# Depthwise convolution of the state space stage: fewer taps on TensorE, two on VectorE, and two pieces of work moved

## The edit

The taps 0, 1 and 3 stay on TensorE. The middle tap (2) is multiplied and added in VectorE's eviction of the "d" block, which was a copy. Tap 4 is a second VectorE instruction (`last_tap`) that works in place on `acc`, with both tensor inputs in SBUF, and the SiLU waits for it. `xcv` gets a second buffer, so ScalarE's copy of a "c" block waits for the last tap of the unit two before it instead of the tap matmuls of the unit before it. `dgw` has three diagonals instead of five and is written in two instructions. Apart from the convolution, TensorE's second `state_product` of a slot comes behind the slot's outputs and score, and ScalarE's Ln and Exp of `rin` come at the head of the slot's other work.

```diff
@@ -903,7 +903,8 @@
             El = [sb("El%d" % i, [80, 2, 2, 256], BF16, ph) for i in range(2)]
             wc = [sb("wc%d" % i, [128, 8, 128], BF16, ph) for i in range(3)]
             wz = sb("wz", [128, 8, 256], BF16, ph)
-            dgw = [sb("dgw%d" % i, [128, 5, 128], BF16, ph) for i in range(2)]
+            dgw = [sb("dgw%d" % i, [128, 3, 128], BF16, ph) for i in range(2)]
+            xcv2 = sb("xcv2", [128, 2310], BF16, ph)
             sz = [sb("sz%d" % i, [128, 2, 512], BF16, ph) for i in range(2)]
             onesb = sb("onesb", [128, 128], BF16, ph)
             epsc = sb("epsc", [128, 1], F32, ph)
@@ -914,7 +915,8 @@
             Sst = [big[i][:, 0:16, :] for i in range(2)]
             acc = [wide[i][:, 0:2306] for i in range(2)]
             cout = narrow[0][:, 0:NTOK]
-            xcv = narrow[1][:, 0:2310]
+            xcv = [narrow[1][:, 0:2310], xcv2[:]]
+            TAPS_PE = (0, 1, 3)
 
             SLOTS = range(-32, 136)
             NCH, NPAIR = 128, 64
@@ -1140,8 +1142,8 @@
                             pe.wait_ge(*ct.at("Dhi", "conv", u))
                         pe.wait_ge(*ct.at("tap0", u, b))
                         for c0, c1, q0 in conv_parts(u, b):
-                            for k in range(5):
-                                ins = pe.matmul(ps[:, c0:c1], lhsT=dgw[u % 2][:, k, :], rhs=xcv[:, q0 + k - 2:q0 + k - 2 + c1 - c0], start=(k == 0), stop=(k == 4))
+                            for j, k in enumerate(TAPS_PE):
+                                ins = pe.matmul(ps[:, c0:c1], lhsT=dgw[u % 2][:, j, :], rhs=xcv[u % 2][:, q0 + k - 2:q0 + k - 2 + c1 - c0], start=(j == 0), stop=(j == 2))
                         ins.then_inc(*ct.step("proj", *x))
                         return
                     if x[0] == "c":
@@ -1175,12 +1177,12 @@
                         inter(n + 1)
                     for x in todo[0:before_outputs(n)]:
                         project(x)
-                    for g, s in steps_in(n)[1:2]:
-                        state_product(g, s)
                     if 0 <= n < NCH:
                         outputs(n)
                     if 0 <= n + 2 < NCH:
                         score(n + 2)
+                    for g, s in steps_in(n)[1:2]:
+                        state_product(g, s)
                     for x in todo[before_outputs(n):]:
                         project(x)
 
@@ -1201,19 +1203,27 @@
                 def keep_projection(x):
                     u, b = x[1:]
                     act.wait_ge(*ct.at("proj", *x))
-                    act.wait_ge(*(ct.at("proj", "d", u - 1, 4) if u >= 1 else ct.at("mhalf", "xcv")))
+                    act.wait_ge(*(ct.at("tap", u - 2, 4, 5) if u >= 2 else ct.at("mhalf", "xcv")))
                     w = 512 if b < 4 else 256
-                    src, dst = ring_bank(x)[:, 0:w], xcv[:, 4 + 512 * b:4 + 512 * b + w]
+                    src, dst = ring_bank(x)[:, 0:w], xcv[u % 2][:, 4 + 512 * b:4 + 512 * b + w]
                     if b == 0 and u % 4 == 3:
-                        src, dst = src[:, 256:512], xcv[:, 260:516]
+                        src, dst = src[:, 256:512], xcv[u % 2][:, 260:516]
                     elif b == 0:
                         src = src.rearrange("p (s t) -> p s t", s=2)
-                        dst = xcv[:, 2:518].rearrange("p (s t) -> p s t", s=2)[:, :, 0:256]
+                        dst = xcv[u % 2][:, 2:518].rearrange("p (s t) -> p s t", s=2)[:, :, 0:256]
                     act.activation(out=dst, in_=src, func=AF.Copy).then_inc(*ct.step("tap0", u, b))
 
                 for n in SLOTS:
                     if 0 <= n + 3 < NCH:
                         decays(n + 3)
+                    p = pair_ended(n, 5)
+                    if p is not None:
+                        act.wait_ge(*ct.at("ssum", p))
+                        if p >= 2:
+                            act.wait_ge(*ct.at("yo", p - 2))
+                        act.activation(out=rin[p % 2][:], in_=ring_bank(("s", p))[:, 0:256], func=AF.Ln, scale=1.0 / 256.0, bias=epsc[:, 0:1]).then_inc(*ct.step("lnb", p))
+                        act.wait_ge(*ct.at("lnb", p))
+                        act.activation(out=rin[p % 2][:], in_=rin[p % 2][:], func=AF.Exp, scale=-0.5).then_inc(*ct.step("rin", p))
                     todo = [x for x in blocks_in(n) if x[0] in "cz"]
                     for x in todo[0:1]:
                         if x[0] == "c":
@@ -1226,14 +1236,6 @@
                         if p >= 2:
                             act.wait_ge(*ct.at("ssum", p - 2))
                         act.activation(out=sq[p % 2][:], in_=e2[p % 3][:], func=AF.Square).then_inc(*ct.step("sq", p))
-                    p = pair_ended(n, 5)
-                    if p is not None:
-                        act.wait_ge(*ct.at("ssum", p))
-                        if p >= 2:
-                            act.wait_ge(*ct.at("yo", p - 2))
-                        act.activation(out=rin[p % 2][:], in_=ring_bank(("s", p))[:, 0:256], func=AF.Ln, scale=1.0 / 256.0, bias=epsc[:, 0:1]).then_inc(*ct.step("lnb", p))
-                        act.wait_ge(*ct.at("lnb", p))
-                        act.activation(out=rin[p % 2][:], in_=rin[p % 2][:], func=AF.Exp, scale=-0.5).then_inc(*ct.step("rin", p))
                     for x in todo[1:2]:
                         if x[0] == "c":
                             keep_projection(x)
@@ -1241,7 +1243,7 @@
                         u = (n + 29) // 4
                         if 0 <= u < 32:
                             for h in range(2):
-                                act.wait_ge(*ct.at("tap", u, 4 if h else 0, 4))
+                                act.wait_ge(*ct.at("tap", u, 4 if h else 0, 5))
                                 if u > 0:
                                     act.wait_ge(*ct.landed("cst", u - 1, h))
                                 c0, c1 = (510, NTOK) if h else (256 if u % 4 == 3 else 0, 510)
@@ -1290,16 +1292,29 @@
                     if u >= 2:
                         dve.wait_ge(*ct.at("proj", "d", u - 2, 4))
                     wk = vecs[:, V_CONVW:V_CONVW + 160].rearrange("p (k c) -> p k c", c=32)[:, :, chan(u):chan(u) + 1]
-                    dve.tensor_tensor(out=dgw[u % 2][:], in0=identb[:].unsqueeze(1).broadcast_to([128, 5, 128]), in1=wk.broadcast_to([128, 5, 128]),
-                                      op=ALU.mult).then_inc(*ct.step("Dhi", "conv", u))
+                    for j, w in ((0, 2), (2, 1)):
+                        ins = dve.tensor_tensor(out=dgw[u % 2][:, j:j + w, :], in0=identb[:].unsqueeze(1).broadcast_to([128, w, 128]),
+                                                in1=wk[:, TAPS_PE[j]:TAPS_PE[j] + w].broadcast_to([128, w, 128]), op=ALU.mult)
+                    ins.then_inc(*ct.step("Dhi", "conv", u))
 
                 def keep_conv(u, b):
                     dve.wait_ge(*ct.at("proj", "d", u, b))
                     if u >= 2:
                         dve.wait_ge(*ct.at("csilu", u - 2, 0 if b == 0 else 1))
-                    c0 = 256 if b == 0 and u % 4 == 3 else 0
-                    c1 = (510, 512, 512, 512, 258)[b]
-                    dve.tensor_copy(out=acc[u % 2][:, 512 * b + c0:512 * b + c1], in_=ring_bank(("d", u, b))[:, c0:c1]).then_inc(*ct.step("tap", u, b, 4))
+                    ps, wcol = ring_bank(("d", u, b)), V_CONVW + 64 + chan(u)
+                    for c0, c1, q0 in conv_parts(u, b):
+                        ins = dve.scalar_tensor_tensor(out=acc[u % 2][:, 512 * b + c0:512 * b + c1], in0=xcv[u % 2][:, q0:q0 + c1 - c0], scalar=vecs[:, wcol:wcol + 1],
+                                                       in1=ps[:, c0:c1], op0=ALU.mult, op1=ALU.add)
+                    ins.then_inc(*ct.step("tap", u, b, 4))
+
+                def last_tap(u, b):
+                    dve.wait_ge(*ct.at("tap", u, b, 4))
+                    wcol = V_CONVW + 128 + chan(u)
+                    for c0, c1, q0 in conv_parts(u, b):
+                        part = acc[u % 2][:, 512 * b + c0:512 * b + c1]
+                        ins = dve.scalar_tensor_tensor(out=part, in0=xcv[u % 2][:, q0 + 2:q0 + 2 + c1 - c0], scalar=vecs[:, wcol:wcol + 1],
+                                                       in1=part, op0=ALU.mult, op1=ALU.add)
+                    ins.then_inc(*ct.step("tap", u, b, 5))
 
                 def skip_weights(g):
                     if g >= 2:
@@ -1334,22 +1349,30 @@
                         skip_weights(n // 16 + 1)
                     for x in kept[0]:
                         keep_conv(*x)
+                        if n % 4 == 2:
+                            last_tap(*x)
                     if n % 4 == 0 and 0 <= u < 32:
                         conv_weights(u)
                     if 0 <= n + 1 < NCH:
                         scaled_inter(n + 1)
                     for g, s in steps_in(n)[0:1]:
                         step_state(g, s)
+                    if n % 4 == 3:
+                        for x in kept[0]:
```

(6 more changed lines are left out.)

## What the kernel has to compute

```python
def dwconv_centred(x, w, bias):
    ch = x.shape[-1]
    y = lax.conv_general_dilated(x, w[:, None, :].astype(x.dtype), (1,),
                                 [(SSD_CONV_W // 2, SSD_CONV_W // 2)],
                                 dimension_numbers=('NWC', 'WIO', 'NWC'), feature_group_count=ch)
    return y + bias

def ssd_inputs(xbc, dt_raw, p):
    xbc = jax.nn.silu(dwconv_centred(xbc, p['ssd_conv_w'], p['ssd_conv_b']))
    xs, bm, cm = jnp.split(xbc, [SSD_INNER, SSD_INNER + SSD_BC], axis=-1)
    ...
```

## The kernel as it stood

| what | value |
|---|---|
| median of 3 runs | 2034.75 us (2029.76 to 2309.35) |
| the profiled execution, device time | 2040.12 us |
| its span, slowest of 8 cores (the others from 2018.2) | 2039.1 us |
| PE matmul, busy | 1824.2 us (89%) |
| VectorE (DVE) / ScalarE (ACT) / GpSimd (POOL), busy | 905.6 / 954.8 / 834.7 us |
| first and last tap matmul (L1144), from the start of the span | 770.0 / 1479.9 us |
| all tap matmuls (L1144), x920 | 170.5 us busy |
| all copies of "d" blocks (L1302), x160 | 96.3 us busy |
| all copies of "c" blocks (L1212), x160 | 86.6 us busy |

### Profiler output for the unedited kernel

How to read it: one execution, slowest core, us unless ns; L and a number is a source line. 1 busy time by engine, 2 the same in 40 slices (tenths; PEclk the granted TensorE clock), 3 DMA queues, 4 the chain that set the end, 5 groups by cost and what they waited for, 6 DMA issues and landing times.

```text
span 2039.1 us, 36157 instructions; the slowest of 8 cores (2018.2 to 2039.1 us)
## 1 busy us (share of the span) xinstructions
PE 1824.2 (89%) x10592; PEld 956.0 (47%) x10592; DVE 905.6 (44%) x1446; ACT 954.8 (47%) x1437; POOL 834.7 (41%) x838
## 2 busy tenths in 40 slices
PE   4679999999999659989999999999976899999996
PEld 1324444444444545546565556555544444444442
DVE  2336656675666222445555555555544311111122
ACT  3225455455454203467676767666675611222121
POOL 0010441523505100756766676766686400012245
PEclk9689999999999669999999999999998899999999
DMA  7822353353422133885768666666569462273246
GB/s 243 206 61 33 68 86 42 77 77 51 92 33 54 41 66 63 121 136 104 132 113 130 119 128 113 124 117 120 108 125 160 118 135 32 68 200 73 54 122 206
DMA packets 399395, 211.69 MB, mean 104 GB/s; under 512 B 248614, under 2 KB 379686, under 8 KB 398567
## 3 DMA queue, kind: packets, MB, share of 16 engines
q1 hardware_dynamic: 322312, 173.60, 36.3%
q0 software_dynamic: 76896, 35.79, 15.9%
HBM read 150.19 MB, written 45.09 MB: 96 GB/s over the span
## 4 chain that ended last, share of the span: by engine, by line
PE 76%; DMA 7%; issue 5%; ACT 4%; DVE 3%; POOL 3%; SPq 2%; POOLq 0%; ACTq 0%; DVEq 0%
PE ps_all L1522 11%; PE ps_all L1154 10%; PE ps_all L413 6%; PE ps_all L1144 6%; PE ps_all L506 5%; PE ps_all L1529 5%; PE ps_all L1161 5%; PE ps_all L431 5%; PE ps_all L455 3%; PE ps_all L207 3%; PE ps_all L1066 2%; DMA s_wst<-w_mod 2%; PE ps_all L1503 2%; PE ps_all L1120 1%; PE ps_all L489 1%
## 5 line engine op out<-in xcount | busy, mean ns | idle before, releaser
L1154 PE MATMUL ps_all<-s_hT,s_wc 128*128 128x512 bf16 (+1 forms) x1280 | 270.2, 357 | 33.3 <-DMA s_wc<-w_in 24.2
L1381 POOL TENSOR_TENSOR s_Sm<-s_SS,s_etot 128x512 f32<-128x512 f32 x128 | 133.5, 1043 | 150.3 <-DVE s_SS L1287 114.0
L1192 ACT ACTIVATE s_Dec<-ps_all 128x1024 f32<-128x1024 f32 x128 | 130.8, 1022 | 120.0 <-PE ps_all L1066 116.0
L1154 PEld LDWEIGHTS ps_all<-s_hT,s_wc 128*128 128x128 bf16 x1280 | 123.5, 98 | 134.4 <-issue 43.0
L1402 POOL TENSOR_TENSOR s_Ds<-s_Dec 128x512 f32<-128x512 f32 x128 | 162.0, 1267 | 47.0 <-ACT s_Dec L1192 46.5
L1144 PE MATMUL ps_all<-s_narrow,s_dgw 128*128 128x512 bf16 (+3 forms) x920 | 170.5, 332 | 2.6 <-DVE s_wide L1302 2.6
L1212 ACT ACTIVATE s_narrow<-ps_all 128x512 bf16<-128x512 f32 (+1 forms) x160 | 86.6, 542 | 175.1 <-PE ps_all L1154 174.8
L1560 ACT ACTIVATE s_sg<-ps_all 128x512 f32<-128x512 f32 x64 | 38.2, 597 | 260.0 <-PE ps_all L1529 259.9
L1373 POOL TENSOR_TENSOR s_xw<-s_stm,s_wsc 128x512 bf16<-128x512 bf16 x136 | 145.9, 1080 | 25.7 <-DMA s_stm<-cv_scr 25.7
L1270 DVE TENSOR_TENSOR s_gi<-ps_all,s_ecum 128x512 bf16<-128x512 f32 x128 | 88.2, 689 | 151.8 <-PE ps_all L1088 151.8
L413 PE MATMUL ps_all<-s_wr,s_hT 128*128 128x512 bf16 x576 | 136.7, 382 | 0.0
(11 more groups left out here) (171 smaller groups left out, 3287.0 us busy)
## 6 DMA issues: line engine op xcount, KB each, us to landing
s_cvt<-cv_scr SPq DMA_DIRECT2D x64, 256.0 KB, 3.2
cv_scr<-s_narrow SPq DMA_DIRECT2D x32, 448.5 KB, 3.2
s_wst<-w_mod SPq DMA_DIRECT2D x6, 2048.0 KB, 14.7
s_xt<-x SPq DMA_DIRECT2D x16, 512.0 KB, 7.8
s_wr<-w_in POOLq DMA_DIRECT2D x8, 1024.0 KB, 10.8
yr_scr<-s_ygT SPq DMA_DIRECT2D x32, 256.0 KB, 2.6
s_wc<-w_in POOLq DMA_DIRECT2D x32, 256.0 KB, 5.6
ysT_scr<-s_yo SPq DMA_DIRECT2D x64, 128.0 KB, 2.9
```

Source lines behind the costliest of these rows:

```text
L1154: ins = pe.matmul(ps[:, c0:w], lhsT=wc[u % 3][:, kc, :], rhs=hT[:, kc, t0 + c0:t0 + w], start=(kc == 0), stop=(kc == 7))
L1192: act.activation(out=Dec[m % 2][:].rearrange("p a b -> p (a b)"), in_=bank(2, 2), func=AF.Exp).then_inc(*ct.step("Dec", m))
L1381: pool.tensor_tensor(out=Sm[:].rearrange("p d (r q) -> p d r q", q=64), in0=S32[(q - 1) % 2][:].rearrange("p d (r q) -> p d r q", q=64), i ...
```

## Expected

TensorE was taken to bound the kernel while convolution units and scan chunks share slots. Taps 68 us plus moves 15 us, less 38 us charged for VectorE's added work, gave 45 us saved, so 1990 us, range 1964 to 2026.

## Timing with the edit

The edit cost 1.3% of the run time.

The changed kernel takes 2058.22 us (median of 4 runs, 2056.7 to 2062.7), against 2032.88 us for the kernel before. The ratio is 1.0133, with a 95% interval of 1.0107 to 1.016: it is slower by 1.3%, about 27 us by the ratio, where 45 us less were forecast. The profiled execution took 2062.7 us, and its slowest core spans 2061.5 us.

The account below looks back on a forecast made before the run.

Parts of the forecast that it names:

- The moves: TensorE idle time before state products (19.8 us) and before projections (8.7 us, ScalarE's `rin`): 15 us counted back.
- Two of five taps are 68 us, nearly all on the path: TensorE's tap matmuls: about 68 us less for 160 blocks, 2.1 us per unit, nearly all on the path setting the end.
- The eviction with the middle tap, some 0.07 us longer: VectorE's eviction, a copy of 618 ns: was to become about 0.07 us longer with the middle tap in it.
- The last tap waits about 0.5 us for GpSimd: VectorE's last tap, reading two SBUF tensors like the `dgw` product: 0.5 us of waiting for GpSimd assumed for each tap.
- The SiLU comes 2 to 4 us later per unit, of which the ring hides most; 38 us charged: Four of five last taps precede the SiLU in one slot; ring hides most of the delay; 1.2 us per unit charged.
- The strongest way to the other side: Last taps each wait 1.5 us or more; TensorE stands 128 us in all: 2080 us; slower by over 2% given 0.08.

## Afterwards

### Why the prediction was wrong

The kernel was forecast to go from about 2035 to 1990 us; it went to 2058, ratio 1.0133 (1.0107 to 1.016). The main cause is the in-place VectorE instruction for tap 4. With it left out the changed kernel has a ratio of 0.973 to the kernel before, so it costs about 82 us. Most of that, some 50 us, comes from its two inputs in SBUF, with which GpSimd's work holds it up: a stand-in, an instruction of the same size and in the same place with one SBUF input, brought the kernel to 2009 us. The trace of the changed kernel agrees: the 92 last taps with no GpSimd instruction beside them took at most 0.75 us, the other 92 up to 5.19 us. The changed parts, by the ratios of the runs times 2035 us:

| part | by which runs | us |
|---|---|---|
| the two moves | moves alone, 0.9898 | -21 |
| two taps off TensorE, the middle one in the eviction | changed kernel without tap 4 (0.973), less the moves | -34 |
| a second VectorE instruction for each block, not held up itself | one-input stand-in (0.988), less the kernel without tap 4 | +30 |
| the same, held up by GpSimd | changed kernel (1.0133), less the stand-in | +52 |
| sum | | +27 |

Rows three and four compare kernels that were not timed together, each through the kernel before beside it, and the stand-in's ratio has no interval. Up to 11 us of the fourth row may be bare length, by which the stand-in (94.09 us busy) was shorter than the evictions of the same shapes (105.4 us). And the third row holds more than length: with the stand-in VectorE's order shifts, and four small products for the skip connection (`s_Dd`, 128x128, two SBUF inputs, 0.35 us before) and two `dgw` products are held by GpSimd for 5.4 to 5.5 us each. TensorE stood 17.6 us directly behind them.

Point by point:

- **The moves, forecast at 15 us back.** Right: with them alone the kernel took 2019.13 us, ratio 0.9898, about 21 us. Up to the last tap matmul TensorE's waits for the state sum fell from 19.7 to 11.8 us and the 9.5 us of waits for `rin` went, while those for evictions rose from 2.6 to 7.7 us.
- **Two of five taps are 68 us, nearly all on the path.** The busy time was right, 63 us: the tap matmuls fell from 170.5 to 107.8 us. What it is worth was wrong: 34 us, with no last tap in the kernel at all. In that run TensorE stood 12.1 us for evictions and 12.7 us for the state sum, and the 512 z matmuls took 127.3 us busy where the kernel with the moves alone had 118.5. A TensorE that does less reaches the others' results earlier; the prediction took its share of busy time as if the rest of the slot had no limits of its own. How the missing half splits between waits and clock was not tested.
- **The eviction with the middle tap, some 0.07 us longer.** The size did not matter: on the 128x512 blocks it takes 0.74 us, where the copy took 0.69.
- **The last tap waits about 0.5 us for GpSimd.** The mechanism and the mean were right: 0.44 us per block of 160, from 176.63 us of last taps and 105.53 us of evictions of the same shapes. The spread was missed. Eight last taps of 2.7 to 5.2 us hold 30 of the 71 us. The kernel before had shown such a case: its `dgw` product of 3.51 us was read as a wait for two GpSimd instructions, but three were over before it ended (they start at 1209.68, 1210.91 and 1211.91 us).
- **The SiLU comes 2 to 4 us later per unit, of which the ring hides most; 38 us charged.** This is the step that failed. The delay was about right: ahead of the SiLUs of the 32 units ScalarE waited 102.7 us for VectorE, where it waited 21.4 us before, 2.5 us more per unit. But the cost did not come by that path. TensorE waited 4.6 us for ScalarE's decays and 82.3 us for evictions and state sums (22.3 before), which stand behind held instructions in VectorE's own list. The sum of the prediction had nothing for that path. The last tap cost 82 us instead of 38. In one slot two last taps took 5.85 us where the evictions of the same blocks had taken 1.40, TensorE waited 4.48 us for the eviction behind them, and its next eight matmuls took 3.57 us instead of 1.89, at a granted clock of 0.50.
- **What the prediction did not see at all: other instructions are held too.** The second step of the skip connection's product (`s_Dd`, two SBUF inputs, code unchanged) went from 4.9 to 34.9 us for its 16 instructions. Six of them took 5.3 to 5.5 us beside four GpSimd instructions in a row, and TensorE stood 17.2 us for the state sums directly behind them. Without the last tap they took 5.6 us together.
- **The strongest way to the other side, 1.5 us or more per last tap and 2080 us.** Its size was off and its direction right: a mean stretch of less than a third of that was enough, together with the halved gain from the taps, for a slower kernel.

With 82 us instead of 38 alone the sum would have been 68 + 15 - 82 = 1 us faster. It takes the halved gain as well to reach the measured side: 34 + 21 - 82 = -27 us.

The same in TensorE's own terms, in the profiled executions and up to the last tap matmul: its waits for VectorE went from 22.5 to 83.4 us, 49 us of that directly behind the eight long last taps and the six long `s_Dd` products. The same 1792 projection matmuls were 411.6 us busy (277.3 and 134.3) instead of 389.3 (270.2 and 119.1). So 61 us of waits and 22 us of slower matmuls stand against 63 us of saved ones and the 9.5 us for `rin`. That is 11 of the 22.4 us between the two spans; the rest lies in smaller waits, the other matmuls and the stretch behind the last unit.

Two rivals fell. The place of the last taps: with all of them behind the evictions of their slot the kernel took 2068.82 us, ratio 1.016 (1.0115 to 1.0204), and the waits only moved (12.0 to 25.4 us for evictions ahead of tap matmuls, 2.2 to 11.0 for the scores, 31.4 to 36.5 for the state sum). The bare length of VectorE's work as the whole cause: with the last tap directly behind each eviction the kernel took 2074.52 us when it read SBUF twice and 2051.71 us when it read PSUM and SBUF, with as many instructions in the same order. Length may not be free either: VectorE was busy for 77% of the stretch from 1141 to 1345 us, where it was 56%, and it works its list in order, with results in it that TensorE needs. But how much of the table's 30 us is length and how much the other held instructions was not tested.

### What to carry to other kernels

Work that is taken from the busiest engine is worth its busy time only as far as the next engine's results are there earlier; measure that part by leaving the new work out altogether, and the new work by a stand-in. Before an elementwise step goes to VectorE beside a busy GpSimd, look at where its tensor inputs lie: here it kept its length with one of them in PSUM, with both in SBUF it waited through up to four GpSimd instructions, and everything behind it in VectorE's list waited too. Judge such waits by the longest one and by what stands behind it, not by the mean. And compare the unchanged instructions before and after as well: a shifted order can bring an old one beside GpSimd's work.

### What the hardware showed

- An instruction of VectorE with two SBUF inputs was held beside GpSimd's work, often for the GpSimd instruction that was running and sometimes for up to four. In the changed kernel one last tap took 5.19 us, from 1040.68 to 1045.87, and ended 0.56 us behind four GpSimd instructions in a row (1040.84 to 1045.31 us). In the kernel before one `dgw` product took 3.51 us, where its median is 0.82. Another last tap, from 1225.31 to 1226.85 us, took 1.54 us: it ended 0.55 us behind one GpSimd instruction, although the next began at 1226.26; that one took 1.70 us instead of 1.27. The Trainium skill says in "SBUF — State Buffer", section "SBUF: two separate sides", that VectorE and GpSimd lock a shared port pair for a whole instruction, and that a VectorE instruction takes part only in a two-port mode or with two SBUF inputs. The trace agrees on who is concerned: directly behind its eviction, the same last tap takes 0.61 to 0.62 us in the mean with an input in PSUM and 0.90 to 0.93 us without.
- What decides between a short and a long hold is open. In the changed kernel all 14 holds of more than 2.5 us began while GpSimd was issuing a DMA (0.88 or 0.94 us) with its next instructions right behind, and the 76 last taps, `dgw` and `s_Dd` instructions that began during one of its computing instructions took at most 1.77 us. But with all last taps behind the evictions, five of 4.6 to 4.7 us began during a computing instruction.
- One SBUF input is not always enough to be safe. With all last taps behind the evictions, the first step of the `s_Dd` product (a `tensor_scalar` from bf16 to bf16 with one tensor input in SBUF, 0.25 us in the changed kernel) took 5.4 us four times. The one-input stand-in for the last tap (a `tensor_reduce` from bf16 to f32) never took more than 0.69 us.
- It goes the other way too, but weakly. GpSimd's `Ds` sum, 1.267 us in the median and never over 1.292 us in the kernel before, took up to 1.705 us in the changed kernel; its 128 instances went from 162.0 to 166.5 us.
- A 4.48 us wait cost TensorE another 1.7 us afterwards, 3.57 against 1.89 us for eight matmuls, with the granted clock at 0.50. The Trainium skill's "TensorE: Matmul & The Clock Gate", section "Part 1: The HAM clock gate (the "warmup" mystery)", says that a gate passes half of the clock's pulses or all of them, by how busy the engine was; the 0.50 and 1.00 of these stretches agree.
